# A gated delta rule whose tiles are prepared between the state steps of the tile in front

## The chip, the cores and the metric

The kernel runs on one core of a Trainium2 chip. Its engines are TensorE (PE, with its weight loads shown as PEld), VectorE (DVE), ScalarE (ACT), GpSimd (POOL) and SyncE (SP, which issues DMA). They run at the same time, each through its own program in order, and wait for one another by semaphores. The metric is the device time of one execution in microseconds (us); smaller is better.

## What is computed

One layer of an encoder over 1024 tokens: projections, a gated delta rule with 4 heads, a sparse attention that takes the top 256 keys of each query, and a mixture of experts. The change is in the delta rule and in where the top-k rounds are run. The delta rule works on chunks of 64 tokens:

```python
decay = exp(where(causal, g[..., :, None] - g[..., None, :], -inf))
kb = k * beta[..., None]
a_strict = where(strict, einsum("bnhid,bnhjd->bnhij", kb, k) * decay, 0.0)
rhs = concatenate([v * beta[..., None], kb * exp(g)[..., None]], axis=-1)
u, w = triangular_solve(a_strict + eye(CHUNK), rhs)      # split in two
qk = einsum("bnhid,bnhjd->bnhij", q, k) * decay
q_dec, k_dec = q * exp(g)[..., None], k * exp(g[..., -1:] - g)[..., None]

def step(S, inp):                                        # over the chunks
    v_new = u_c - w_c @ S
    o = q_c @ S + qk_c @ v_new
    S = S * gt + k_c.T @ v_new
    return S, o
```

Only step needs the state S. All ahead of it depends on one chunk's q, k, v, g and beta.

## The kernel before

The 1024 tokens are 8 tiles (NT) of 128, each two chunks; the four heads lie side by side in 512 columns. The stages follow each other: projections and convolutions, the delta loop over t, the attention over u = 0 to 31 (8 tiles by 4 heads, u // 4 is the tile), output projection, experts.

One turn of the delta loop, as each engine's program has it:

- Preparation. VectorE scales the turned q, k, v into kn, qn, bv, kb and qd (L1431 to L1438), takes the difference of the gates into ET (L1441, L1442), ScalarE makes its exponential (L714), VectorE masks it (L1445) and forms A and QKT from two groups of Gram products (L1449, L1451) and the first X transposed, XT (L1454, L1455). TensorE transposes kn, kb, qn and qd (L1020), ScalarE copies each out of PSUM. TensorE transposes XT (L1029) and ScalarE copies it to X. GpSimd makes kbe and kd (L508, L509), then five masked forms CT of A (L514), then the gate copy gbt of the tile to come (L503), from which TensorE makes the gate rows in bank 7 with the matrix tri.
- Solve. Five levels refine X and XT: products of CT and X (P1), a copy by ScalarE, products with XT and X, subtractions by VectorE (L1462, L1464).
- State. TensorE makes w, ScalarE copies it to wT. Then for each of the two chunks (cc): values (vn = u - w S), copied by ScalarE; outputs (o and the update of S); VectorE's update of S (L1472). At the end VectorE sums squares (L1478) and gates the output (L1479). The transposes of the next tile's q, k and v (turn_qkv, L1003) are put between these steps, three groups of four.

TensorE starts the transposes of tile t + 1 only when tile t's output has been read (s_oz_ready), and VectorE's program has the preparation of t + 1 behind L1479 of t.

The top-k of the attention is made in rounds of 8 (pick): MAX8 (L1391) and MATCH_REPLACE (L1392) over a row of scores, each waiting for the one ahead. There are 32 rounds for each of 6 tiles, 192 in all, in the order of the tiles. SPLIT deals them over VectorE's program: 106 + 44 beside the convolutions, then 6 in each turn of the delta loop (1 behind the gates, 2 behind the first XT, 1 ahead of w, 1 ahead of each state update) until they are used up, in tile 6. The last 32 belong to the last tile, whose scores have 1024 columns.

In the attention, each u runs through the reduction that adds the mask and takes the maximum (L1514), its scaling (L1517), the exponential on ScalarE (L752), transposes on TensorE (L1106), and their copies out of PSUM: groups of up to 512 columns, by turns on ScalarE and VectorE (L1502). Up to u = 15 a head has one group, so VectorE copies for every second head; from u = 16 on it has two.

## Time and profile before

| | us |
|---|---|
| runs | 2634.79, 2645.85, 2647.76 |
| median | 2645.85 |
| the profiled execution | 2640.03 |
| its span | 2638.2 |
| delta loop, first operation of tile 0 on VectorE to L1479 of tile 7 | 530.3 to 988.9 |
| attention, to the last L1524 | 998 to 1115.7 |

The profile is of one execution. TensorE is busy 87% of the span by the page (its ends are modelled), VectorE 56%, ScalarE 36%, GpSimd 23%. These are means over stages: the delta loop is 459 us of the span, and the experts behind 1500 us take most of it. TensorE's clock is granted at one of two levels, 1.2 and 2.4 GHz; the column PEclk gives its mean as a share of 2.4 GHz. A timeline row has the start, the duration, the engine, the line of the kernel, the form, the number of instructions merged into it, and in brackets the idle time before it with what ended it. A product of 128 rows and columns in this precision takes two instructions, so x8 is one product for each of four heads; a transpose takes one.

### The profile page before, as it was taken

How to read it: one execution, taken by the hardware profiler on the slowest of the kernel's cores; microseconds unless marked ns; L12 is line 12 of the kernel's file. 1: busy time of each engine (PE TensorE's matmuls, PEld its weight loads, DVE VectorE, ACT ScalarE, POOL GpSimd, SP SyncE). 2: the span in 40 equal slices, each digit the busy share in tenths (PEclk: the TensorE clock that was granted, in tenths of full speed). 3: DMA queues.
4: the chain of work that ended last, by engine and by line, in shares of the span. 5: the costliest groups of instructions: out<-in, count | busy, mean ns of one | idle time of the engine just before them, and what ended most of it. 6: DMA issues, size and time to landing. Idle time of an engine off the chain costs nothing.

```text
span 2638.2 us, 35466 instructions
## 1 busy us (share of the span) xinstructions
PE 2307.5 (87%) x12152; PEld 1682.0 (64%) x12153; DVE 1474.6 (56%) x2101; ACT 962.9 (36%) x1392; POOL 594.7 (23%) x598
## 2 busy tenths in 40 slices
PE   6979999977888877889987699999999999999991
PEld 2544444655666555624553488888898888888881
DVE  1159999766656534301462268656546665655655
ACT  2141122211111114300311367556546665655642
POOL 0000000012111110000007533333333333433343
PEclk8969999778778878999988799999999999999996
DMA  7010010000000001080251589888878888877964
GB/s 244 1 64 0 32 64 1 0 1 1 1 1 1 1 1 64 15 309 24 98 201 33 174 275 339 279 235 265 282 217 267 272 286 266 277 229 235 307 158 143
DMA packets 124048, 373.39 MB, mean 142 GB/s; under 512 B 18515, under 2 KB 24782, under 8 KB 123982
## 3 DMA queue, kind: packets, MB, share of 16 engines
q1 hardware_dynamic: 90462, 279.09, 28.0%
q0 software_dynamic: 32368, 89.24, 16.0%
q10 hardware_dynamic: 1152, 4.19, 0.4%
q8 instruction: 41, 0.67, 0.1%
q14 instruction: 25, 0.20, 0.0%
HBM read 321.28 MB, written 72.16 MB: 149 GB/s over the span
## 4 chain that ended last, share of the span: by engine, by line
PE 68%; DMA 14%; DVE 7%; issue 4%; ACT 3%; POOL 3%; ACTq 1%; PEldq 0%; SPq 0%; POOLq 0%; DVEq 0%; PEld 0%
PE psum L864 61%; DMA arena<-xn_tokens,idx_now 11%; PE psum L1224 4%; POOL dispatch L543 2%; DMA arena<-in_ada_w_dram 1%; ACT arena L598 1%; PE psum L1239 1%; DVE arena L1462 1%; DVE arena L1472 1%; PE psum L1106 1%; DVE arena L1705 1%; DVE arena L1455 0%; DMA arena<-in_w_out_dram 0%; ACT wh_d L598 0%; DVE arena L1464 0%
## 5 line engine op out<-in xcount | busy, mean ns | idle before, releaser
L864 PE MATMUL psum<-arena 128*128 128x128 f32 (+6 forms) x3728 | 1044.3, 438 | 72.8 <-ACT arena L598 31.1
L864 PEld LDWEIGHTS psum<-arena 128*128 128x128 f32 (+3 forms) x3728 | 581.5, 200 | 517.6 <-issue 399.9
L598 ACT ACTIVATE arena<-psum 128x512 f32<-128x512 f32 (+4 forms) x367 | 239.8, 654 | 738.7 <-PE psum L864 500.1
L1645 DVE TENSOR_TENSOR wl<-raw,wh 128x2048 fp32r<-128x2048 f32 x96 | 216.6, 2283 | 85.0 <-ACT wh L598 85.0
L1681 DVE SCALAR_TENSOR_TENSOR arena<-arena,psum 128x128 f32<-128x128 f32 x204 | 70.4, 346 | 272.2 <-ACT arena L832 271.2
L577 POOL DMA_INDIRECT moe_sum<-arena,idx_out x104 | 181.6, 1746 | 148.8 <-ACT arena L598 72.0
L864 PE MATMUL psum<-wl,xT_high 128*128 128x256 f32 x1632 | 212.3, 283 | 0.0
L864 PEld LDWEIGHTS psum<-wl,xT_high 128*128 128x128 f32 x1632 | 203.2, 192 | 0.0
L572 POOL TENSOR_TENSOR idx_out<-arena,idx_zero 128x1 int32<-128x1 int32 x104 | 94.1, 905 | 427.7 <-DMA moe_sum<-arena,idx_out 427.7
L598 ACT ACTIVATE wh<-raw 128x2048 fp32r<-128x2048 f32 x96 | 180.0, 1912 | 4.5 <-DMA moe_sum<-arena 4.5
L1391 DVE MAX8 m<-arena 128x8 f32<-128x384 f32 (+5 forms) x192 | 171.5, 893 | 5.7
L1392 DVE MATCH_REPLACE8 arena<-m,arena 128x384 f32<-128x384 f32 (+5 forms) x192 | 168.0, 875 | 0.0
L832 ACT ACTIVATE arena<-psum 128x128 f32<-128x128 f32 x204 | 56.7, 278 | 278.2 <-PE psum L864 278.2
L1645 DVE TENSOR_TENSOR xT_low<-psum,xT_high 128x1024 fp32r<-128x1024 f32 x103 | 126.1, 1225 | 56.8 <-ACT xT_high L598 56.8
L1224 PE MATMUL psum<-ident,arena 128*128 128x128 f32 x824 | 121.2, 276 | 36.6 <-DMA arena<-xn_tokens,idx_now 36.2
L1645 DVE TENSOR_TENSOR wl<-raw,wh_gu 128x2048 fp32r<-128x2048 f32 x64 | 146.1, 2282 | 0.0
L864 PE MATMUL psum<-wh_gu,xT_high 128*128 128x256 f32 x912 | 121.4, 286 | 14.8 <-ACT wh_d L598 10.8
L565 POOL DMA_INDIRECT arena<-xn_tokens,idx_now x104 | 108.1, 1039 | 112.4 <-issue 65.5
L864 PE MATMUL psum<-wl,hT_high 128*128 128x512 f32 x408 | 127.8, 394 | 0.0
L864 PEld LDWEIGHTS psum<-wh_gu,xT_high 128*128 128x128 f32 x912 | 114.3, 191 | 19.6 <-issue 17.1
L1224 PEld LDWEIGHTS psum<-ident,arena 128*128 128x128 f32 x824 | 95.0, 141 | 44.0 <-DMA arena<-xn_tokens,idx_now 43.9
L598 ACT ACTIVATE wh_gu<-raw 128x2048 fp32r<-128x2048 f32 x64 | 118.8, 1911 | 0.0
(300 smaller groups left out, 2828.9 us busy)
## 6 DMA issues: line engine op xcount, KB each, us to landing
raw<-in_exp_w_gate_dram SPq DMA_DIRECT2D x64, 1024.0 KB, 7.3
raw<-in_exp_w_up_dram SPq DMA_DIRECT2D x64, 1024.0 KB, 9.4
raw<-in_exp_w_down_dram SPq DMA_DIRECT2D x64, 1024.0 KB, 13.5
arena<-in_ada_w_dram SPq DMA_DIRECT2D x12, 2048.0 KB, 8.6
arena<-in_w_in_dram SPq DMA_DIRECT2D x5, 2048.0 KB, 7.8
arena<-in_x_dram SPq DMA_DIRECT2D x16, 512.0 KB, 12.4
arena<-in_w_out_dram SPq DMA_DIRECT2D x2, 2048.0 KB, 10.8
x_rows<-arena SPq DMA_DIRECT2D x8, 512.0 KB, 12.0
```

The source lines that it names most:

```text
L543: pool.indirect_dma_start(table_dram, bass.IndirectOffsetOnAxis(dest_i[:, j:j + 1], 0), pay[:, 2 * j:2 * j + 2], None).then_inc(s_slots_ou ...
L565: pool.indirect_dma_start(xg, None, xn_dram, bass.IndirectOffsetOnAxis(idx_now[i][:, 0:1], 0), bounds_check=T - 1, oob_is_err=False).then_ ...
L572: pool.tensor_tensor(idx_out[i][:, 0:1], tbl[:, bass.ds((pair * 2 + i) * 2, 1)], idx_zero[:, 0:1], ALU.add).then_inc(s_idx_s, 1)
L577: pool.indirect_dma_start(acc_dram, bass.IndirectOffsetOnAxis(idx_out[i][:, 0:1], 0), ysb[:, i * D:(i + 1) * D], None, compute_op=ALU.add) ...
L598: return act.activation(out_, in_, ACT.Copy, **kw)
L832: act.activation(sge[:, f * P:(f + 1) * P], bank(BGU[f])[:, 0:P], ACT.Silu).then_inc(s_silu_done, 1)
L864: return pe.matmul(out_, lhsT, rhs, start=first, stop=last)
L1224: ins = pe.transpose(bank(0, 2)[:, k * P:(k + 1) * P], xg[:, k * P:(k + 1) * P], ident[:, :])
L1391: link(dve.max(m8[:, :], sc))
L1392: link(dve.match_replace(sc, m8[:, :], sc, TAKEN))
L1645: return tt(out_, x_, high.bitcast(F32), ALU.subtract)
L1681: stt(out=hme[:, k * P:(k + 1) * P], in0=sge[:, k * P:(k + 1) * P], scalar=tf[:, bass.ds((b0 + b) * 2 + 5, 1)], in1=bank(BGU[k])[:, P:2 * ...
```

## The change

Everything of tile t + 1 that needs no state is made between the state steps of tile t. The order in TensorE's program is written out by hand: solve(t), the twelve transposes of turn_qkv(t + 1), w, values of chunk 0, one group of the four key and query transposes (turn_k), outputs of chunk 0, two groups, values of chunk 1, the last group and the Gram products for A (gram 0), outputs of chunk 1, the transpose of XT (turn_first) and the Gram products for QKT (gram 1). The gate rows of t + 1 stand in the first level of solve(t). solve(t + 1) waits for X, for QKT (at_ready), and for the output and state of tile t.

VectorE has gate_decay and rows of t + 1 ahead of the first state update, first_solve of t + 1 between the two, and QKT (queries) behind L1479. ScalarE's and GpSimd's programs follow. XT, bv, kbe, kd, qdT and QKT get a second buffer; A takes the place of kbT. The PSUM banks are dealt anew: the transposes go to banks 1, 2, 0, 1 in place of 3 to 6, X to bank 1, the Gram products to 2 and 0.

The top-k rounds are dealt anew too: in each turn of the delta loop two ahead of the first state update and one behind it; none behind the gates, XT or the solve. The last tile has only the two. The rest, PICKS_BESIDE = 1 ahead of each reduction from u = 2 on, stand in the attention.

```diff
-SPLIT = {"before conv": [106] + [4] * 11, "first": 2, "gates": 1, "w": 1, "state": 1}
+PICKS_BESIDE = 1
+SPLIT = {"before conv": [106] + [4] * 11, "rows": 2, "solve": 1}
...
-        (kn, qn, bv, kb, kbe, kd, qd, knT, kbT, qnT, qdT, gbt, ET, AT, QKT) = [dn(i) for i in range(15)]
+        (kn, qn, kb, qd, knT, kbT, qnT, gbt, ET, bv0, kbe0, kd0, qdT0, QKT0, bv1) = [dn(i) for i in range(15)]
+        AT = kbT
...
+        XT1, QKT1 = at(R_PAN + 28, HALF), at(R_PAN + 30, HALF)
+        kbe1, kd1, qdT1 = pre[0][:, 0:HALF], pre[1][:, 0:HALF], at(R_PAN + 22, HALF)
+        XT, bv, kbe, kd, qdT, QKT = (XT0, XT1), (bv0, bv1), (kbe0, kbe1), (kd0, kd1), (qdT0, qdT1), (QKT0, QKT1)
...
-                if t:
-                    pool.wait_ge(s_w_full, t)
-                    pool.wait_ge(s_ods_full, 2 * t)
-                pool.tensor_tensor(heads(kbe), heads(kn), per_head(gates[:, 7, col]), ALU.mult).then_inc(s_pool_k, 1)
-                pool.tensor_tensor(heads(kd), heads(kn), per_head(gates[:, 4, col]), ALU.mult).then_inc(s_pool_k, 1)
-                pool.wait_ge(s_at_ready, 2 * (t + 1))
+                if t >= 2:
+                    pool.wait_ge(s_w_full, t - 1)
+                    pool.wait_ge(s_ods_full, 2 * (t - 1))
+                pool.tensor_tensor(heads(kbe[t % 2]), heads(kn), per_head(gates[:, 7, col]), ALU.mult).then_inc(s_pool_k, 1)
+                pool.tensor_tensor(heads(kd[t % 2]), heads(kn), per_head(gates[:, 4, col]), ALU.mult).then_inc(s_pool_k, 1)
+                pool.wait_ge(s_at_ready, 2 * t + 1)
...
+            def turned(t, i):
+                act.wait_ge(s_t_full, 4 * t + i + 1)
+                if i == 1 and t:
+                    act.wait_ge(s_ct_ready, 5 * t)
+                copy((knT, kbT, qnT, qdT[t % 2])[i], bank((1, 2, 0, 1)[i])).then_inc(s_t_act, 1)
...
+                if more:
+                    decay_exp(t + 1)
                 act.wait_ge(s_w_full, t + 1)
                 copy(wT, bank(6)).then_inc(s_w_ready, 1)
-                for cc in range(2):
-                    R = slice(cc * CHUNK, (cc + 1) * CHUNK)
-                    act.wait_ge(s_vn_full, 2 * t + cc + 1)
-                    copy(vn[R, :], bank(7)[R, :]).then_inc(s_vn_ready, 1)
+                vn_rows(t, 0)
+                if more:
+                    for i in range(3):
+                        turned(t + 1, i)
+                vn_rows(t, 1)
+                if more:
+                    turned(t + 1, 3)
                 act.wait_ge(s_ods_full, 2 * (t + 1))
                 if t:
                     act.wait_ge(s_oz_ready, t)
                 act.activation(osq, bank(3), ACT.Square).then_inc(s_o_sq, 1)
+                if more:
+                    first_x(t + 1)
...
+            def turn_qkv(t):
+                for i in (1, 0, 2):
+                    for h in range(H):
+                        ins = pe.transpose(bank(i)[:, HSL(h)], qkvT[:, 4 * i + h, TILE(t)], ident[:, :])
+                    ins.then_inc(s_qkv_full, 1)
...
+            def turn_k(t, i):
+                pe.wait_ge(s_kk_full, 4 * t + i + 1)
+                if i == 3:
+                    pe.wait_ge(s_t_act, 4 * t + 1)
+                for h in range(H):
+                    ins = pe.transpose(bank((1, 2, 0, 1)[i])[:, HSL(h)], (kn, kb, qn, qd)[i][:, HSL(h)], ident[:, :])
+                ins.then_inc(s_t_full, 1)
+
+            def gram(t, i):
+                pe.wait_ge(s_t_act, 4 * t + i + 2)
+                for h in range(H):
+                    ins = mm(bank((2, 0)[i])[:, HSL(h)], knT[:, HSL(h)], (kbT, qnT)[i][:, HSL(h)], True, True)
+                ins.then_inc(s_p_kk, 1)
+
+            def turn_first(t):
+                pe.wait_ge(s_t_act, 4 * t + 4)
+                pe.wait_ge(s_xt1_ready, t + 1)
+                for h in range(H):
+                    ins = pe.transpose(bank(1)[:, HSL(h)], XT[t % 2][:, HSL(h)], ident[:, :])
+                ins.then_inc(s_x1_full, 1)
+
+            def solve(t):
+                x_t = XT[t % 2]
+                pe.wait_ge(s_x1_ready, t + 1)
+                pe.wait_ge(s_at_ready, 2 * t + 2)
                 if t:
                     pe.wait_ge(s_oz_ready, t)
                     pe.wait_ge(s_o_sq, t)
-                for i, src in enumerate((kn, kb, qn, qd)):
-                    pe.wait_ge(s_kk_full, 4 * t + i + 1)
-                    for h in range(H):
-                        ins = pe.transpose(bank(3 + i)[:, HSL(h)], src[:, HSL(h)], ident[:, :])
-                    ins.then_inc(s_t_full, 1)
-                pe.wait_ge(s_t_act, 4 * t + 4)
-                for i, (l_, r_) in enumerate(((knT, kbT), (knT, qnT))):
-                    for h in range(H):
-                        ins = mm(bank(i)[:, HSL(h)], l_[:, HSL(h)], r_[:, HSL(h)], True, True)
-                    ins.then_inc(s_p_kk, 1)
-                pe.wait_ge(s_xt1_ready, t + 1)
-                for h in range(H):
-                    ins = pe.transpose(bank(2)[:, HSL(h)], XT[:, HSL(h)], ident[:, :])
-                ins.then_inc(s_x1_full, 1)
-                pe.wait_ge(s_x1_ready, t + 1)
+                    pe.wait_ge(s_s_ready, 2 * t)
...
+                    if l == 0 and t + 1 < NT:
+                        gate_rows(t + 1)
...
+            for t in range(NT):
+                more = t + 1 < NT
+                solve(t)
+                if more:
+                    turn_qkv(t + 1)
                 pe.wait_ge(s_pool_k, 2 * (t + 1))
...
+                if more:
+                    pe.wait_ge(s_dd_ready, t + 2)
+                values(t, 0)
+                if more:
+                    turn_k(t + 1, 0)
+                outputs(t, 0)
+                if more:
+                    turn_k(t + 1, 1)
+                    turn_k(t + 1, 2)
+                values(t, 1)
+                if more:
+                    turn_k(t + 1, 3)
+                    gram(t + 1, 0)
+                outputs(t, 1)
+                if more:
+                    turn_first(t + 1)
+                    gram(t + 1, 1)
...
-                pick(SPLIT["w"])
...
+                if more:
+                    gate_decay(t + 1)
+                    rows(t + 1)
+                pick(SPLIT["rows"])
+                state(t, 0)
+                if more:
+                    pick(SPLIT["solve"])
+                    first_solve(t + 1)
+                state(t, 1)
...
+                if more:
+                    queries(t + 1)
...
+                if 2 <= u < NT * H:
+                    left = ROUNDS * len(SEL_TILES) - picked[0]
+                    pick(min(left, PICKS_BESIDE) if u < (NT - 1) * H else left)
```

TensorE's program, from the second state step of tile 0 to the solve of tile 1, before (arena is the big SBUF buffer that holds nearly all tiles):

```order
L1003 MATMUL psum<-ident,arena 128x128 x4
L864 MATMUL psum<-arena 64x128 x8
L1003 MATMUL psum<-ident,arena 128x128 x4
L864 MATMUL psum<-arena 64x128 x8
L864 MATMUL psum<-arena 128x128 x4
L864 MATMUL psum<-tri,arena 128x128 x4
L1020 MATMUL psum<-ident,arena 128x128 x16
L864 MATMUL psum<-arena 128x128 x8
L1029 MATMUL psum<-ident,arena 128x128 x4
L864 MATMUL psum<-arena 128x128 x60
```

The same engine now, from the end of the solve of tile 0 to the outputs of its second chunk:

```order
L1033 MATMUL psum<-ident,arena 128x128 x12
L893 MATMUL psum<-arena 128x128 x4
L893 MATMUL psum<-arena 64x128 x8
L1047 MATMUL psum<-ident,arena 128x128 x4
L893 MATMUL psum<-arena 64x128 x8
L893 MATMUL psum<-arena 128x128 x4
L1047 MATMUL psum<-ident,arena 128x128 x8
L893 MATMUL psum<-arena 64x128 x8
L1047 MATMUL psum<-ident,arena 128x128 x4
L893 MATMUL psum<-arena 128x128 x4
L893 MATMUL psum<-arena 64x128 x8
L893 MATMUL psum<-arena 128x128 x4
```

The sixteen transposes L1020 of before, in one piece behind the state, stand as L1047 in three pieces between the state steps; the transposes of q, k and v (L1003, now L1033) have moved from three places to one ahead of w.

VectorE's program in the attention, u = 1 to 3, before:

```order
L1502 COPY arena<-psum 128x128
L1514 ISA arena,st<-psum,arena 128x128
L1514 ISA st 128x1
L1517 TENSOR_SCALAR st<-st 128x1
L1514 ISA arena,st<-psum,arena 128x128
L1514 ISA st 128x1
L1517 TENSOR_SCALAR st<-st 128x1
```

And now:

```order
L1591 COPY arena<-psum 128x128
L1463 MAX m<-arena 128x8
L1464 MATCH_REPLACE arena<-m,arena 128x1024
L1606 ISA arena,st<-psum,arena 128x128
L1606 ISA st 128x1
L1609 TENSOR_SCALAR st<-st 128x1
L1463 MAX m<-arena 128x8
L1464 MATCH_REPLACE arena<-m,arena 128x1024
L1606 ISA arena,st<-psum,arena 128x128
L1606 ISA st 128x1
L1609 TENSOR_SCALAR st<-st 128x1
```

A round of 1024 columns stands ahead of each reduction (L1514, now L1606), nineteen times, up to u = 20.

## Rows read from the trace of the kernel before

**Rows 1.** Timeline, ScalarE, copies of X: start us, us, engine, line, form, idle before, releaser.

```profile
544.41 0.60 ACT L598 ACTIVATE arena<-psum 128x512 f32<-128x512 f32 x1 [5.72 <-PE psum L1029]
...
833.17 0.60 ACT L598 ACTIVATE arena<-psum 128x512 f32<-128x512 f32 x1 [6.13 <-PE psum L1029]
...
886.06 0.60 ACT L598 ACTIVATE arena<-psum 128x512 f32<-128x512 f32 x1 [6.87 <-PE psum L1029]
...
941.88 0.60 ACT L598 ACTIVATE arena<-psum 128x512 f32<-128x512 f32 x1 [5.46 <-PE psum L1029]
```

**Rows 2.** Timeline, TensorE, state steps of tile 5, same columns.

```profile
851.54 1.16 PE L864 MATMUL psum<-arena 128*128 128x128 f32 x8 [0.51 <-DVE arena L1462]
853.38 2.96 PE L864 MATMUL psum<-arena 64*64 64x128 f32 x16 [0.69 <-ACT arena L598]
856.27 0.66 PE L1003 MATMUL psum<-ident,arena 128*128 128x128 f32 x4
857.02 4.04 PE L864 MATMUL psum<-arena 128*64 128x128 f32 x24
...
862.35 2.96 PE L864 MATMUL psum<-arena 64*64 64x128 f32 x16 [0.70 <-DVE arena L1472]
...
865.99 4.04 PE L864 MATMUL psum<-arena 128*64 128x128 f32 x24
```

**Rows 3.** Timeline, VectorE, preparation of tile 5.

```profile
818.87 0.69 DVE L1478 TENSOR_REDUCE st<-arena 128x4 f32<-128x512 f32 x1
...
824.38 0.68 DVE L1441 TENSOR_TENSOR arena<-psum,gates 128x512 f32<-128x512 f32 x1
...
825.44 1.22 DVE L1391 MAX8 m<-arena 128x8 f32<-128x1024 f32 x1
...
828.01 0.69 DVE L1445 TENSOR_TENSOR arena<-arena,tri 128x512 f32<-128x512 f32 x1
...
830.79 1.63 DVE L1455 TENSOR_TENSOR arena<-ident,arena 128x512 f32<-128x512 f32 x1
```

**Rows 4.** Timeline, GpSimd, masks of tile 5 and the next gate copy.

```profile
830.11 7.15 POOL L514 TENSOR_TENSOR arena<-arena 128x512 f32<-128x512 f32 x5 [6.19 <-DVE arena L1451]
837.19 0.61 POOL L503 COPY arena<-gates 128x512 f32<-128x512 f32 x1
```

**Rows 5.** Windows: second steps of tiles 5, 6, 7, then preparation; third from last: TensorE's clock.

```profile
862.30:871.30 9.00, 8.67 (x52) 5.38 (x52) 3.64 (x8) 1.19 (x2) 0.00 (x0) 1.00 0.00 0
...
915.80:928.20 12.40, 12.30 (x50) 7.59 (x51) 4.36 (x9) 1.19 (x2) 0.00 (x0) 0.61 0.00 0
...
973.70:987.60 13.90, 12.00 (x40) 6.36 (x40) 1.10 (x4) 1.74 (x3) 0.00 (x0) 0.50 0.00 1
...
822.00:826.00 4.00, 3.79 (x16) 3.14 (x16) 3.97 (x5) 1.87 (x4) 1.91 (x2) 0.50 0.01 4
826.00:833.00 7.00, 2.58 (x20) 2.28 (x20) 6.83 (x9) 1.04 (x2) 2.89 (x2) 0.97 0.00 0
```

**Rows 6.** Timeline, TensorE, tile 3 at the low clock.

```profile
747.67 5.00 PE L864 MATMUL psum<-arena 64*64 64x128 f32 x16 [0.24 <-DVE arena L1472]
...
753.65 7.01 PE L864 MATMUL psum<-arena 128*64 128x128 f32 x24
```

**Rows 7.** Attention: VectorE's waits for L1502 (total us, times, longest), then timeline rows.

```profile
DVE arena L1502 <- PE psum L1106: 59.1, 24, 3.9
...
1001.80 0.29 DVE L1502 COPY arena<-psum 128x128 f32<-128x128 f32 x1 [2.32 <-PE psum L1106]
...
1028.81 0.69 DVE L1514 CUSTOM_DVE_ANT_0 arena<-psum,arena 128x512 f32<-128x512 f32 x1
...
1029.74 0.71 ACT L752 ACTIVATE arena<-arena,st 128x512 f32<-128x512 f32 x1
...
1039.49 0.69 DVE L1502 COPY arena<-psum 128x512 f32<-128x512 f32 x1 [2.91 <-PE psum L1106]
...
1058.44 0.42 DVE L1502 COPY arena<-psum 128x256 f32<-128x256 f32 x1 [1.04 <-PE psum L1106]
```

More of the change, by code:

```diff
@@ new lines, in outputs @@
+            def outputs(t, cc):
+                R = slice(cc * CHUNK, (cc + 1) * CHUNK)
+                pe.wait_ge(s_vn_ready, 2 * t + cc + 1)
+                for h in range(H):
+                    C = slice(h * DH + cc * CHUNK, h * DH + (cc + 1) * CHUNK)
+                    mm(bank(3)[R, HSL(h)], qdT[t % 2][:, C], S_st[:, HSL(h)], True, False)
+                    mm(bank(3)[R, HSL(h)], QKT[t % 2][R, C], vn[R, HSL(h)], False, True)
+                for h in range(H):
+                    ins = mm(bank(4 + cc)[:, HSL(h)], kd[t % 2][R, HSL(h)], vn[R, HSL(h)], True, True)
+                ins.then_inc(s_ods_full, 1)
@@ L1050, in _ @@
+            pe.wait_ge(s_nrm_ready, 1)
+            turn_qkv(0)
+            gate_rows(0)
+            for i in range(4):
+                turn_k(0, i)
+            gram(0, 0)
+            turn_first(0)
+            gram(0, 1)
+            for t in range(NT):
+                more = t + 1 < NT
+                solve(t)
+                if more:
+                    turn_qkv(t + 1)
                 pe.wait_ge(s_pool_k, 2 * (t + 1))
                 for h in range(H):
-                    ins = mm(bank(6)[:, HSL(h)], kbe[:, HSL(h)], XT[:, HSL(h)], True, True)
+                    ins = mm(bank(6)[:, HSL(h)], kbe[t % 2][:, HSL(h)], XT[t % 2][:, HSL(h)], True, True)
@@ L1446, in _, with queries, state @@
                 dve.wait_ge(s_p_kk, 2 * t + 1)
[L1447 to L1456 removed]
+                tt(AT, bank(2), ET, ALU.mult).then_inc(s_at_ready, 1)
+                dve.wait_ge(s_at_ready, 2 * t + 1)
+                link(tt(heads(XT[t % 2]), heads(AT), each_head(lvl[0]), ALU.mult))
+                tt(heads(XT[t % 2]), each_head(ident[:, :]), heads(XT[t % 2]), ALU.subtract).then_inc(s_xt1_ready, 1)
+            def queries(t):
+                dve.wait_ge(s_p_kk, 2 * t + 2)
+                tt(QKT[t % 2], bank(0), ET, ALU.mult).then_inc(s_at_ready, 1)
+            def state(t, cc):
+                dve.wait_ge(s_ods_full, 2 * t + cc + 1)
+                for h in range(H):
+                    gcol = t * H + h
+                    ins = stt(out=S_st[:, HSL(h)], in0=S_st[:, HSL(h)], scalar=gates[:, 5 + cc, gcol:gcol + 1],
+                              in1=bank(4 + cc)[:, HSL(h)], op0=ALU.mult, op1=ALU.add)
+                ins.then_inc(s_s_ready, 1)
+                dve.wait_ge(s_s_ready, 2 * t + cc + 1)
+            gate_decay(0)
+            rows(0)
+            first_solve(0)
+            queries(0)
+            for t in range(NT):
+                more = t + 1 < NT
+                x_t = XT[t % 2]
                 dve.wait_ge(s_x1_ready, t + 1)
```

105 lines of the change are left out of this document (39 added, 66 removed).

## Prediction

> **What bounds the kernel now.** I read the periods of the delta loop first, then the path through one of its tiles, then the clock, then the stage behind the loop, where some of the moved work reappears.
>
> The loop makes eight tiles. From the copy of X that opens the solve of tile 0 to the same copy of tile 7 are 941.88 - 544.41 = 397.5 us, 56.8 a tile [rows 1]. Tile 5 had TensorE at full clock nearly throughout: 886.06 - 833.17 = 52.9 us. Its path has three legs:
>
> - solve: from X copied, 833.8, to the first matmul of w, 851.54: 17.7 us [rows 1, 2].
> - state: w at 851.54, values at 853.38, outputs at 857.02, the state on VectorE, values again at 862.35, outputs 865.99 to 870.03 [rows 2], VectorE's state (1.15): 19.7 us, to 871.2.
> - preparation of the next tile, which starts only there. In the one ahead of tile 5, VectorE runs from 818.87 (L1478) to 832.4 (end of L1455), and X is ready at 833.8 [rows 1, 3]: 14.9 us.
>
> Three chains in series; the change lays the third beside the second.
>
> **The new cycle, at full clock.** I lay the pieces out from the end of the solve, called 0:
>
> 1. Three groups of four transposes (turn_qkv) now stand ahead of w: 3 x 0.66 = 2.0 [rows 2]. Before, they hid in waits for ScalarE and for the state. w, 1.16, ends at 3.15. Its copy and the handovers take 853.38 - 851.54 - 1.16 = 0.7: values at 3.85. ScalarE's exponential of the next decay now stands ahead of that copy, but VectorE's gate difference takes 1.1 (824.38 to 825.44 [rows 3]), so both lie beside the transposes.
> 2. Values 2.96, the copy of vn 0.7 (with a group of 0.66 in it), outputs 4.04: 11.55. State and handovers took 862.35 - 857.02 - 4.04 = 1.3; the two groups that now stand there need the same. 12.85.
> 3. Values and the copy of vn, 3.65, with a group in it. Then four Gram products before the second outputs, with nothing to hide behind: 1.05 (the w row less its tail). Outputs 4.04: 21.6.
> 4. State with its handover 1.25, L1478 and L1479 1.2 (0.69 is L1478 [rows 3]; in a row they overlap a little), then the next tile's QKT, 0.7 like L1445 of the same shape [rows 3], for which the next solve waits by name. X's transpose and copy run beside these. Next solve: 24.8.
>
> VectorE's load fits. First step: gates 1.1, the five operations from L1431 to L1438 4.3 (824.38 - 818.87 less the 1.2 of the two ahead), two picks of 2.57 (825.44 to 828.01) [rows 3] make 10.5 of the 11.55; a third would be late by 1.5. Second: the pick ends at 16.6, the Gram product at 17.6, A and the first X take 0.7 + 0.7 + 1.63 and end at 20.7, before 21.6.
>
> The solve: before, VectorE's two picks which stand behind L1455, blocked its first level by about 1.2 (an estimate: their end, 832.4 + 5.1, against X ready at 833.8 and 2.4 for the level's first half), which goes. In their place four gate products stand in that level. They need GpSimd's copy, 0.6, which is behind five masks of 7.15 [rows 4]: masks from 18.3 to 25.45, copy to 26.05, gates to 27.25, against 26.0 at which TensorE could go on: 1.3 late. The solve keeps its 17.8. Cycle: 24.8 + 17.8 + 0.3 for new handovers = **42.9 us**, 10.0 less than tile 5's 52.9.
>
> Against the mean of 56.8 the gain is 13.9 x 7 = 97 if the clock always stays up. The first preparation loses its pick and its masks no longer wait for QKT: about 2. The last tile has nothing to overlap. Together **-99 us** at full clock.
>
> **The clock.** The second step took 12.4 us in tile 6, at a granted clock of 0.61, and 9.0 in tile 5, at 1.00 [rows 5]. The fall comes some time after the solve, when TensorE runs products with 64 rows or columns. At the low level (1.2 GHz) values cost 5.00 and outputs 7.01 [rows 6], at 2.4 GHz 2.96 and 4.04: a factor of 1.7. The new order breaks these stretches with full-width work. What stays unbroken is 0.7 of nothing and 2.96 of values behind w. If the clock falls there and stays down to the end of the section, 17.7 us of TensorE's work (all of the above but turn_qkv and w) stretch by 0.7: 12.4. Bounds: none of seven boundaries, or all. I take 2.5 of seven: the tile whose steps held is the nearest in density, and the weakest place is still there: **+31 us**.
>
> From 822 to 826 TensorE ran sixteen transposes and nothing else, at 0.50; from 826 on it was granted 0.97 [rows 5]. So here the clock rose behind transposes alone. The Trainium skill (TensorE: Matmul & The Clock Gate, Part 4) says that transposes do not count as work for the clock; by that rule the added groups hold nothing, and the time would be that of the second rival below. The trace disagrees.
>
> **What the picks cost behind the loop.** Of 192 rounds the loop took 42 and now takes 8 x 2 + 7 = 23. The other 19, on 1024 columns, go to the attention, one ahead of each reduction L1514 for u = 2 to 20: 49 us of VectorE. It idles there (59.1 us ahead of L1502 alone [rows 7]), but this is the latency of its own chain: reduction, exponential, transposes, copy, and the next reduction behind the copy. Up to u = 15 two heads share one such chain. At 512 columns: two picks 5.14, two reductions of 0.93 (1028.81 to 1029.74), exponential 0.71, transposes 0.66 with two handovers of 0.1, copy 0.6: 9.2. At 128 columns each of the five pieces is up to 0.4 shorter (L1502 0.29 instead of 0.69 [rows 7]): 7.4. Seven pairs at 8.3 on average: 58, before 1039.49 - 1001.80 = 37.7. For u = 16 to 20 each head has its own copy: 0.2 + 2.57 + 1.05 + 1.0 + 0.9 = 5.7, five are 28.5, before 1058.44 - 1039.49 = 19.0. Sum: 20.5 + 9.5 = 30, and 3 for a low clock while TensorE idles: **+33 us**. Bounds: 0, if all hid, and 49. I take the chain's value, since nothing in it can run beside the pick on VectorE.
>
> **Sum.** -99 + 31 + 33 = -35. The profiled execution took 2640.03 (span 2638.2), 5.8 below the median of 2645.85 and inside the runs' 2634.79 to 2647.76. Forecast: 2640 - 35 = **2605 us**.
>
> **Rivals.**
>
> - The clock holds at every boundary. For it: tile 5, and more full-width work than there. Against: the stretch behind w. -99 + 33: 2574.
> - The added groups don't hold the clock, and it falls behind the first outputs as it mostly does now. The second step's 10.2 us of TensorE work stretch by 7, the tail by 1.5: cycle 51.4. -7 x 5.4 - 2 + 33 = -7: 2633. For it: seven of eight second steps are low now, the last of them at 0.50 from end to end [rows 5]. Against: the transposes' row above.
> - Slower: the clock is low from w on at all seven. 20.8 us of TensorE work cost 14.6 more: cycle 57.5. The loop gains nothing (+5 - 2) and the picks' 33 remain: 2676. The change is a loss from a cycle of 56.8 - (33 - 2)/7 = 52.4 us upward. For it: the low clock comes now with these very products. Against: it would have to fall earlier than in most tiles now, with denser work.
> - The picks hide in the attention. For it: VectorE's waits there. Against: each stands ahead of the reduction on which its head waits. At 2.5 low boundaries -68: 2572.
>
> **How the numbers follow.** One to four low boundaries (2586 to 2624), the forecast: 0.56. All high: 0.14. Falls as now: 0.13. All low: 0.08. Hidden picks: 0.05. Picks at their full 49 (2621): 0.04. The range, 2572 to 2640, leaves out the slower case and a little at both ends. A measurement of this kernel tells about 0.5% (13 us) from no change; faster by more than that 0.75, within it 0.15, slower 0.10.
>
> **What would show it.** Copies of X 42.9 us apart where the clock is 1.00 and some 12 more where it falls, 47.4 on average. turn_qkv between solve and w, 2.0 us. VectorE waiting for the outputs in both steps, not the reverse. The next solve right behind QKT, and in its first level a wait for the gate copy. In the attention every second head's copy 7.4 to 9.2 us after the last up to u = 15. A mean cycle over 50, or an attention longer by under 20 or over 45, would make the forecast wrong.

## The result and the profile after

| | before | after | after, run again |
|---|---|---|---|
| executions, us | 2621 to 2648 (4) | 2561, 2563, 2607, 2613 | 2574 to 2587 (5) |
| median | 2640.3 | 2584.9 | 2584.2 (before in those rounds: 2636.6) |
| ratio to before, 95% interval | | 0.972 (0.966 to 0.978) | 0.979 (0.976 to 0.982) |

The changed kernel is faster by 52 to 74 us; the forecast was 35. The first ratio leaves out the executions of 2607 and 2613 us, whose granted clock was lower over the whole (0.918 against 0.94) and of which no trace was kept; the second has all five, and is the steadier figure. The profiled executions took 2561.18 us (span 2559.3) and 2582.76 (span 2580.9).

The spans by stage. A tile is counted from the end of one solve (VectorE's last subtraction) to the end of the next, an attention stretch between VectorE's copies of transposes, the last one up to the last scaling of the output (L1524 before):

| stage, us | before | after | after again | change, and change again | forecast |
|---|---|---|---|---|---|
| to the end of the first solve | 563.5 | 553.4 | 552.9 | -10.1, -10.6 | -2 |
| seven tiles | 396.8 | 298.3 | 313.3 | -98.5, -83.5 | -66 |
| last state steps, to the first copy | 41.5 | 38.9 | 43.2 | -2.6, +1.7 | 0 |
| attention up to u = 20 | 56.6 | 90.6 | 92.8 | +34.0, +36.2 | +33 |
| attention behind that | 56.6 | 56.6 | 57.9 | 0, +1.3 | 0 |
| the rest | 1523.2 | 1521.5 | 1520.8 | -1.7, -2.4 | 0 |
| sum | 2638.2 | 2559.3 | 2580.9 | -78.9, -57.3 | -35 |

So the attention came as reckoned, and the loop gained 18 to 33 us more. The 10 us in the first row are no part of the change: over all profiled kernels here that point lies between 549.6 and 564.2, with either order of the loop.

One tile of the changed kernel, at full clock: the timeline of TensorE (start us, us, engine, line, form, idle before and releaser), which answers to [rows 2]; the first row is the start of the solve, the last that of the next.

```profile
535.55 1.13 PE L893 MATMUL psum<-arena 128*128 128x128 f32 x8 [0.83 <-issue]
537.18 1.16 PE L893 MATMUL psum<-tri,arena 128*128 128x128 f32 x8 [0.50 <-POOL arena L508]
...
553.41 1.53 PE L1033 MATMUL psum<-ident,arena 128*128 128x128 f32 x12 [0.52 <-DVE arena L1554]
554.78 1.06 PE L893 MATMUL psum<-arena 128*128 128x128 f32 x8
556.52 2.96 PE L893 MATMUL psum<-arena 64*64 64x128 f32 x16 [0.69 <-ACT arena L603]
...
560.16 4.04 PE L893 MATMUL psum<-arena 128*64 128x128 f32 x24
564.13 1.09 PE L1047 MATMUL psum<-ident,arena 128*128 128x128 f32 x8
565.50 2.96 PE L893 MATMUL psum<-arena 64*64 64x128 f32 x16 [0.27 <-DVE arena L1537]
...
568.88 5.03 PE L893 MATMUL psum<-arena 128*128 128x128 f32 x32
573.84 0.65 PE L1060 MATMUL psum<-ident,arena 128*128 128x128 f32 x4
...
577.09 1.13 PE L893 MATMUL psum<-arena 128*128 128x128 f32 x8 [1.70 <-DVE arena L1531]
```

The three preparatory groups (L1033) stand between solve and w, the others (L1047) between the state steps, the Gram product inside the 5.03 us in front of the second outputs. The solve starts behind QKT (L1531), and its first level waits for GpSimd's gate copy (L508). From start to start 41.5 us.

VectorE in the same tile: waits for the outputs stand ahead of both states (L1537), and one for the Gram product ahead of A (L1524), so its preparation and its picks (L1463) have room.

```profile
562.29 1.07 DVE L1464 MATCH_REPLACE8 arena<-m,arena 128x896 f32<-128x896 f32 x1
564.32 1.12 DVE L1537 SCALAR_TENSOR_TENSOR arena<-arena,gates,psum 128x128 f32<-128x128 f32 x4 [0.96 <-PE psum L893]
...
570.04 0.69 DVE L1524 TENSOR_TENSOR arena<-psum,arena 128x512 f32<-128x512 f32 x1 [1.56 <-PE psum L893]
...
573.94 1.12 DVE L1537 SCALAR_TENSOR_TENSOR arena<-arena,gates,psum 128x128 f32<-128x128 f32 x4 [0.81 <-PE psum L893]
575.10 0.69 DVE L1568 TENSOR_REDUCE st<-arena 128x4 f32<-128x512 f32 x1
...
576.30 0.68 DVE L1531 TENSOR_TENSOR arena<-psum,arena 128x512 f32<-128x512 f32 x1
```

Windows of single tiles of the changed kernel (third from last: TensorE's granted clock), which answer to [rows 5]; the last two rows cut the last of these tiles: first values, then the next 17 us.

```profile
596.30:637.70 41.40, 37.10 (x256) 28.44 (x256) 26.81 (x50) 9.70 (x20) 10.16 (x8) 1.00 0.01 1
637.70:679.00 41.30, 37.10 (x256) 28.44 (x256) 26.75 (x49) 9.70 (x20) 10.16 (x8) 1.00 0.00 1
679.00:727.30 48.30, 44.34 (x256) 32.69 (x256) 28.07 (x53) 9.81 (x20) 10.16 (x8) 0.82 0.00 1
...
682.10:685.10 3.00, 2.90 (x16) 1.53 (x16) 3.00 (x3) 0.04 (x1) 1.88 (x2) 0.96 0.00 0
685.10:702.00 16.90, 16.90 (x64) 10.57 (x63) 9.16 (x16) 3.57 (x6) 0.00 (x0) 0.50 0.00 0
```

A tile is 41.3 us at 1.00, the last of the seven 40.1. The passage from one solve to the next is called a boundary below, as in the prediction, and it is said to fall when TensorE drops there to the low level (1.2 GHz) for 17 us or more. One of seven fell, for 17 us from the end of the first values on, and took 48.3; two tiles had the low level for a short time in their solve only and took 43.0 at 0.96. Run again, two fell, one for 34 us and one for 27:

```profile
720.20:774.20 54.00, 51.32 (x256) 38.14 (x256) 27.68 (x49) 9.84 (x20) 10.15 (x8) 0.68 0.00 1
774.20:815.50 41.30, 37.09 (x256) 28.44 (x256) 27.55 (x50) 9.71 (x20) 10.15 (x8) 1.00 0.00 1
815.50:866.20 50.70, 47.92 (x248) 34.80 (x248) 27.72 (x50) 9.84 (x20) 9.59 (x7) 0.73 0.00 1
```

The attention, timeline of VectorE, which answers to [rows 7]: the first copy, the pick that follows it, the copies of u = 15 and u = 20.

```profile
890.65 0.29 DVE L1591 COPY arena<-psum 128x128 f32<-128x128 f32 x1 [2.18 <-PE psum L1178]
890.86 1.22 DVE L1463 MAX8 m<-arena 128x8 f32<-128x1024 f32 x1
...
951.71 0.69 DVE L1591 COPY arena<-psum 128x512 f32<-128x512 f32 x1 [1.60 <-PE psum L1178]
...
981.25 0.42 DVE L1591 COPY arena<-psum 128x256 f32<-128x256 f32 x1 [1.20 <-PE psum L1178]
```

### The profile page after: what moved, and what is told of

The parts are those of the page before. It is cut to its first block, busy times and chain, and to the rows that moved or that the text cites. A ratio compares the mean times of both kernels' runs of the same rounds, so it can differ in the third digit from the quotient of the medians.

```text
span 2559.3 us, 35480 instructions
## 1 busy us (share of the span) xinstructions
PE 2258.9 (88%) x12152; PEld 1643.5 (64%) x12153; DVE 1474.2 (58%) x2101; ACT 962.6 (38%) x1392; POOL 592.9 (23%) x598
## 4 chain that ended last, share of the span: by engine, by line
PE 66%; DMA 14%; DVE 7%; POOL 5%; issue 4%; ACT 3%; ACTq 1%; PEldq 0%; SPq 0%; POOLq 0%; DVEq 0%; PEld 0%
PE psum L893 59%; DMA arena<-xn_tokens,idx_now 11%; PE psum L1296 4%; POOL dispatch L548 2%; POOL arena L519 2%; DMA arena<-in_ada_w_dram 2%; DVE arena L1464 1%; PE psum L1311 1%; ACT arena L603 1%; DVE m L1463 1%; ACT wh L603 1%; PE psum L1178 1%; DVE arena L1554 1%; ACTq L851 1%; DVE arena L1797 1%
## 5 line engine op out<-in xcount | busy, mean ns | idle before, releaser
L893 PE MATMUL psum<-arena 128*128 128x128 f32 (+6 forms) x3728 | 1021.8, 430 | 66.4 <-ACT arena L603 20.1
L893 PEld LDWEIGHTS psum<-arena 128*128 128x128 f32 (+3 forms) x3728 | 565.7, 193 | 497.4 <-issue 405.7
L1463 DVE MAX8 m<-arena 128x8 f32<-128x384 f32 (+5 forms) x192 | 171.4, 892 | 5.3
L1737 DVE TENSOR_TENSOR xT_low<-psum,xT_high 128x1024 fp32r<-128x1024 f32 x103 | 126.1, 1225 | 56.7 <-ACT xT_high L603 56.7
```

Source lines behind the costliest of these rows:

```text
L893: return pe.matmul(out_, lhsT, rhs, start=first, stop=last)
L1463: link(dve.max(m8[:, :], sc))
L1737: return tt(out_, x_, high.bitcast(F32), ALU.subtract)
```

## The experiments

Twelve kernels ran. Ratios are to the kernel before of the same rounds (medians 2633 to 2637 us).

**The changed kernel again.**

> The changed kernel itself, five more rounds. Its four executions took 2561 to 2613 us at mean granted clocks of 0.941 to 0.918. Theory (the boundary between two tiles falls to the low clock or not, 12.4 us each, by how its products happen to lie): executions spread over steps between about 2550 (none of seven low) and 2640 (all seven), and the profiled one has as many low boundaries as its time above 2550 divided by 12.4. Rival (something outside the delta loop differs): the loop takes the same in every execution, 357 us from the first copy of X to the first copy of the attention's transposes, and the spread is elsewhere.

Median 2584.2. Of the 22 us between the two profiled executions 15 are in the loop, 313.3 against 298.3 us for the same seven tiles, by falls of the clock; the other tiles keep 41.3 to 41.5, but for one of 43.0 at 0.96. A fall is no fixed 12.4: the one of 17 us cost 6.9, that of 27 us 10.5, that of 34 us 12.7.

**The remaining picks in one block ahead of the attention.**

```diff
+            pick(ROUNDS * len(SEL_TILES) - picked[0])
             dve.wait_ge(s_ont_full, NT)
```

> The 19 remaining rounds of the selection taken out of the attention and put in one block ahead of it, behind the last normalisation, so that nothing but their place changes. Theory (in the attention a round is on the chain of its head, and costs 34 us in all): the attention up to u = 20 returns from 90.6 to 56.6 us, the block costs 19 x 2.57 = 49 us less some 3 us in which VectorE waited there anyway; net +12 us, about 2573 against 2561. Rival (rounds in the attention are hidden and its length comes from the lower clock there): the attention keeps 85 us or more and the kernel is 40 us slower. Second rival (they cost their full length there): no difference.

2583.7 us, ratio 0.978 (0.974 to 0.981). By time it can't be told from the changed kernel, since three boundaries fell in the profiled execution (tiles of 54.0, 48.2 and 47.0 us). By stage it can: the attention up to u = 20 is back at 55.6 us (92.8 run again), and the stretch ahead of it grew from 43.2 to 85.8. Both stages together are 5 us longer than in the changed kernel run again and 12 longer than in its first profiled execution, where 12 was expected. The picks cost the attention 34 to 37 of their 49 us; they neither hide nor cost their full length.

**The clock held in the kernel before.**

```diff
+            def hold(t, b, n):
+                for i in range(n):
+                    h = i % H
+                    pe.transpose(bank(b)[:, HSL(h)], qkvT[:, h, TILE(t)], ident[:, :])
...
                     pe.wait_ge(s_o_sq, t)
+                hold(t, 3, 8)
...
                 ins.then_inc(s_w_full, 1)
+                hold(t, 3, 6)
...
                         turn_qkv(t + 1, 1)
+                    if cc == 0:
+                        hold(t, 5, 6)
```

> The kernel before, with its order untouched, and 20 more full-width transposes a tile on TensorE where it waits: 6 behind w, 6 behind the transposes ahead of the second state step, 8 ahead of the first transpose of the preparation, all into banks that are overwritten next. Theory (transposes hold the clock as products do): the second steps stay mostly at 1.00 and a tile takes 53 to 54 us instead of 56.8, so 15 to 25 us faster than before. Rival (transposes do not count for the clock): second steps at 0.50 as before, the time the same or up to 5 us longer.

> As the run with 20 more transposes a tile in the kernel before, but the same 20 pieces as products of the same operands and width. Theory (both kinds hold the clock): the same time as with the transposes, 15 to 25 us faster than before. Rival (only products count): this one is 15 to 25 us faster and the one with transposes is not. Third case (the gain of the change is overlap alone, the clock falls for another reason): neither is faster.

With transposes 2611.1 us, ratio 0.990 (0.986 to 0.993); with products 2613.7, 0.991 (0.988 to 0.994). Windows of two tiles with the transposes:

```profile
666.60:720.10 53.50, 43.30 (x276) 33.34 (x276) 34.94 (x58) 9.62 (x20) 10.19 (x8) 0.94 0.00 1
720.10:773.10 53.00, 42.66 (x276) 32.47 (x276) 34.90 (x59) 9.62 (x20) 10.18 (x8) 0.94 0.00 1
```

The clock is 0.90 to 0.97 a tile where it was 0.70 to 0.90, and the seven tiles take 372 us with transposes and 380 with products (a product of this type is two instructions in the trace, a transpose one). Work that computes nothing made the kernel 25 us faster. So transposes hold the clock here. The Trainium skill (TensorE: Matmul & The Clock Gate, Part 4) says that transpose mode does not count as busy in the same way. By that rule the first of the two would have been as slow as before, and the measurement decides against it here.

The pair also bounds the clock's share of the gain. The low level costs the kernel before at least these 25 us in its loop, and it still costs the changed kernel 10 us in one profiled execution and 25 in the other. So of the 98 and 84 us that the loop gained, about 15 and none are clock (an estimate from these differences), and some 83 are the new order together with the moved picks.

**The weak stretch behind w filled.**

```diff
                 ins.then_inc(s_w_full, 1)
+                for h in (0, 1, 2, 3, 0, 1):
+                    pe.transpose(bank(3)[:, HSL(h)], qkvT[:, h, TILE(t)], ident[:, :])
                 pe.wait_ge(s_w_ready, t + 1)
```

> The changed kernel with six more full-width transposes a tile, between w and the first values, where TensorE waits 0.7 us for the copy of w and nothing is queued; they go into the bank of the outputs, which is overwritten next. Theory (of the clock term what is left, 9 to 24 us an execution, comes from the weak stretch behind w): no boundary falls for 17 us or more, all seven tiles take 41.4 to 42.0 us, and the five executions lie within 8 us of each other around 2565 to 2575. Rival (the falls have another origin, such as the second step or the phase in which a tile meets the clock's steps): one to three boundaries a run still fall, and the executions spread over 15 us or more around 2584.

2564.8 us (2559 to 2574), ratio 0.972 (0.968 to 0.975), 20 us less than the changed kernel run again, but no less than its two faster executions of the first set (2561 and 2563, ratio 0.972). The tiles decide. The seven take 291.7 us, against 298.3 and 313.3: 43.0, 41.4, 41.3, 41.6, 43.0, 41.3, 40.2. Timeline behind a solve, and one window:

```profile
598.66 1.53 PE L1033 MATMUL psum<-ident,arena 128*128 128x128 f32 x12 [0.52 <-DVE arena L1556]
600.03 1.06 PE L893 MATMUL psum<-arena 128*128 128x128 f32 x8
600.92 0.82 PE L1134 MATMUL psum<-ident,arena 128*128 128x128 f32 x6
```

```profile
640.00:681.30 41.30, 37.75 (x262) 29.06 (x262) 26.78 (x49) 9.70 (x20) 10.16 (x8) 1.00 0.00 1
```

The six cost nothing, and no fall of 17 us is left; the two tiles of 43.0 are at 0.96, as in the changed kernel. The executions lie within 15 us of each other, not within 8 as expected: as much as in the changed kernel run again (13). Other stages have a part in that: the profiled execution, the slowest of the six, has 1531 us behind the attention, the changed kernel's have 1521. In the four profiled executions with the changed loop as it is, every fall of 17 us or more, seven at 28 boundaries, began 5.5 to 5.8 us behind the end of the solve, where the first values end. With the six transposes none is left at seven boundaries, and none at the 14 of the two later kernels that keep them and the picks' place in the loop (the two waits cut, and the best version). That was the place.

**The overlap on TensorE undone.**

```diff
                 vn_rows(t, 0)
-                if more:
-                    for i in range(3):
-                        turned(t + 1, i)
                 vn_rows(t, 1)
                 if more:
-                    turned(t + 1, 3)
+                    for i in range(4):
+                        turned(t + 1, i)
...
-                if more:
-                    turn_k(t + 1, 0)
                 outputs(t, 0)
-                if more:
-                    turn_k(t + 1, 1)
-                    turn_k(t + 1, 2)
                 values(t, 1)
-                if more:
-                    turn_k(t + 1, 3)
-                    gram(t + 1, 0)
                 outputs(t, 1)
                 if more:
+                    for i in range(4):
+                        turn_k(t + 1, i)
+                    gram(t + 1, 0)
```

> The changed kernel with one part undone: TensorE's four groups of transposes and the first Gram product of the next tile stand behind the second outputs again, and ScalarE's four copies behind the second copy of vn. Buffers, banks, VectorE's order and the picks stay. Theory (the gain of the change is the preparation lying beside the state steps): transposes, copies, Gram, A, the first X and its copy, some 10 us, follow the second outputs in series where 3.2 us follow now: a tile of 48 to 49 us at full clock, 50 us slower than the changed kernel, and with bare state steps the clock falls in most second steps again, 15 to 25 us more. Rival (the rows on VectorE alone make the gain, not TensorE's order): a tile of 43 us. Second rival (the clock does not depend on the groups between the steps): 48 to 49 us a tile in all seven.

2656.4 us, ratio 1.009 (1.005 to 1.012): slower than the kernel before. Most tiles take 54.7 us, with 17 to 31 of them at the low clock; 48 to 49 at full clock were expected, and no tile had that:

```profile
627.40 7.00 PE L891 MATMUL psum<-arena 128*64 128x128 f32 x24 [0.68 <-ACT arena L603]
634.33 3.29 PE L1045 MATMUL psum<-ident,arena 128*128 128x128 f32 x16
637.46 1.06 PE L891 MATMUL psum<-arena 128*128 128x128 f32 x8
641.85 1.09 PE L1058 MATMUL psum<-ident,arena 128*128 128x128 f32 x4 [3.34 <-DVE arena L1520]
...
645.48 2.04 PE L891 MATMUL psum<-arena 128*128 128x128 f32 x8 [0.83 <-issue]
```

From the end of the second outputs (634.4) to the next solve (645.5) are 11.1 us instead of 3.2. That is 8 of the 13 us by which a tile is longer than 41.3; the other 5, and a part of the 8, are the low clock. Of the loop's gain of 84 to 98 us 11 are left (385 us against 397). So nearly all of it hangs on TensorE's order, and the doubled buffers and VectorE's order alone bring little. Without it the picks' 34 us turn the change into a loss.

**The picks dealt anew in the kernel before**, nothing else.

```diff
-SPLIT = {"before conv": [106] + [4] * 11, "first": 2, "gates": 1, "w": 1, "state": 1}
+SPLIT = {"before conv": [106] + [4] * 11, "first": 0, "gates": 0, "w": 1, "state": 1}
...
-            pick(ROUNDS * len(SEL_TILES) - picked[0])
...
+                if 2 <= u < NT * H:
+                    left = ROUNDS * len(SEL_TILES) - picked[0]
+                    pick(min(left, 1) if u < (NT - 1) * H else left)
```

> The kernel before with the other half of the change alone: three rounds of the selection a tile in the loop instead of six (none of those that stood in the preparation and in the solve), and the 18 that are left one by one ahead of the reductions of heads 2 to 19. Theory: the preparation loses one of 2.57 us behind the gates less the 0.7 us of the exponential, the solve's first level 1.2 us: 3 us a tile, 22 in all; the attention is 32 us longer; 10 us slower than before, about 2647. Rival (the picks in the loop were all hidden): 32 us slower. Second rival (the picks in the loop cost more than was reckoned, 5 us a tile): no slower than before.

2694.3 us, ratio 1.020 (1.015 to 1.025). The attention is 36.5 us longer (32 were expected), but the loop, from which three picks a tile were taken, is not 22 us shorter but 33 longer: all seven tiles take 61.4 us. Window, then timeline of its state steps:

```profile
677.20:738.60 61.40, 52.39 (x256) 38.36 (x256) 26.87 (x49) 9.72 (x20) 10.15 (x8) 0.69 0.00 1
```

```profile
621.81 7.01 PE L864 MATMUL psum<-arena 128*64 128x128 f32 x24
...
630.10 5.00 PE L864 MATMUL psum<-arena 64*64 64x128 f32 x16 [0.24 <-DVE arena L1472]
...
636.08 7.01 PE L864 MATMUL psum<-arena 128*64 128x128 f32 x24
```

Both steps run at the low clock, the first from the end of its values on; VectorE's own work fell from 34.9 to 26.9 us a tile. None of the three theories has this. The kernel before shows the same in one tile of seven, the one of [rows 6]: 62.4 us at 0.70.

```profile
733.30:795.70 62.40, 52.17 (x256) 38.00 (x256) 34.90 (x58) 9.73 (x20) 10.18 (x8) 0.70 0.00 1
```

The next run asks whether it is the clock alone.

**The same with the clock held**: the kernel before with these picks and with the 20 transposes of the run above.

> The kernel before with fewer picks in the loop (which gave 61.4 us a tile in place of 56.7, 37.5 of them at the low clock in each tile) and the 20 more full-width transposes a tile that held the clock in the kernel before. Theory (removing the picks saved its 3 us of work, and the loss was the clock alone, which now fell in the first state step and stayed low into the next solve): with the clock held a tile takes 50 to 51 us, against 53.2 with the same transposes and all picks; the loop is 355 us, the kernel 2611 + 32 - 20 = about 2623. Rival (the picks' removal itself lengthens the tile, by another wait): 57 us a tile or more at whatever clock.

2625.4 us, ratio 0.998 (0.994 to 1.001). Each tile but the first takes 51.2 us at 0.97, against 53.2 with all picks: the removal saves 2 us a tile, 13 in the loop, where it was reckoned at 3, and what it lost was the clock. By this some 70 of the 83 us above are the order itself (an estimate).

```profile
659.90:711.10 51.20, 41.99 (x276) 32.13 (x276) 26.86 (x50) 9.60 (x20) 10.16 (x8) 0.97 0.00 1
```

**Two waits of the cycle cut** (the changed kernel with the six transposes behind w).

```diff
-                dve.tensor_reduce(st[:, 1, 32 + t * H:32 + (t + 1) * H], heads(osq), AX.X, ALU.add)
                 tt(zg[:, t, :], bank(3), zg[:, t, :], ALU.mult).then_inc(s_oz_ready, 1)
                 if more:
                     queries(t + 1)
+                dve.tensor_reduce(st[:, 1, 32 + t * H:32 + (t + 1) * H], heads(osq), AX.X, ALU.add).then_inc(s_red, 1)
...
-                    if l == 0 and t + 1 < NT:
+                    if l == 1 and t + 1 < NT:
                         gate_rows(t + 1)
```

What needs the sum of squares (ScalarE's next squares, its square root, one DMA) waits for the new semaphore s_red.

> The changed kernel with the six transposes behind w, and two waits of its cycle cut: the product with z and the next queries' decay stand ahead of the sum of squares on VectorE (0.6 us less ahead of the next solve), and TensorE's gate products stand in the solve's second level instead of its first (GpSimd's copy ends 0.3 to 0.5 us too late for the first). Theory (both are on the chain of the cycle): 41.3 becomes 40.3 to 40.4 us a tile, 7 us in all, about 2558 against 2565. Rival (one of them only hides the other, since the solve also waits for its masks): 0.5 us a tile or nothing.

2552.9 us, ratio 0.971 (0.965 to 0.976). Six tiles are 40.5 us and the last 39.6, at 1.00 throughout: 0.9 us less each at full clock, 6 of the 12 us between the medians; with the two tiles of 43.0, which are gone too, the loop is 9 us shorter. The solve's wait behind QKT is 1.11 us instead of 1.70, and none for the gate copy is left:

```profile
622.67 4.76 PE L893 MATMUL psum<-arena 128*128 128x128 f32 x32 [1.11 <-DVE arena L1533]
```

**A third pick ahead of the first state** (with the six transposes).

```diff
-SPLIT = {"before conv": [106] + [4] * 11, "rows": 2, "solve": 1}
+SPLIT = {"before conv": [106] + [4] * 11, "rows": 3, "solve": 1}
```

> The changed kernel with the six transposes behind w, and three rounds instead of two ahead of the first state update: 31 in the loop, 11 in the attention. Theory (VectorE waits 0.95 us there, so a third round of 2.4 to 2.57 makes the state late by 1.5): a tile 42.8 us, the loop 10 us longer, the attention 8 x 1.8 = 14 us shorter, 4 us faster than with two. Rival (the state's delay is absorbed by the wait for the Gram product behind it): a tile stays at 41.3 and it is 14 us faster. Second rival (late outputs also bring the clock down): a boundary or two fall and it is no faster.

2577.9 us, ratio 0.979 (0.973 to 0.985), 13 us slower than with two. The state starts right behind the pick with no wait ahead of it (window of a tile, then VectorE's rows behind the solve's end at 602.0):

```profile
602.00:646.30 44.30, 39.30 (x262) 30.32 (x262) 29.02 (x53) 9.70 (x20) 10.16 (x8) 0.96 0.00 1
```

```profile
613.25 1.08 DVE L1466 MATCH_REPLACE8 arena<-m,arena 128x896 f32<-128x896 f32 x1
614.36 1.12 DVE L1539 SCALAR_TENSOR_TENSOR arena<-arena,gates,psum 128x128 f32<-128x128 f32 x4
```

The clock is low for a time in every tile (0.82 to 0.96, tiles of 44.3 to 49.4 us): the loop loses 35 us, the attention gains 11. This is the second rival. VectorE's load fits with two picks and not with three, as the prediction had reckoned: the state starts 12.4 us behind the solve instead of 11.0 and is 1.4 late (1.5 forecast), which with the clock cost 5 us a tile.

**The picks of the attention behind the scaled maximum**, for u = 9 to 27.

```diff
-                if 2 <= u < NT * H:
-                    left = ROUNDS * len(SEL_TILES) - picked[0]
-                    pick(min(left, PICKS_BESIDE) if u < (NT - 1) * H else left)
...
                     ts(st[:, 1, u:u + 1], st[:, 0, u:u + 1], -SM_SCALE, None, ALU.mult).then_inc(s_mx_ready, 1)
+                    if 9 <= u < (NT - 1) * H:
+                        left = ROUNDS * len(SEL_TILES) - picked[0]
+                        pick(min(left, PICKS_BESIDE) if u < (NT - 1) * H - 1 else left)
```

> The changed kernel with the 19 rounds of the attention in another place: one behind the scaled maximum of heads 9 to 27 instead of ahead of the reduction of heads 2 to 20. Theory (a round costs what VectorE does not wait anyway; behind the maximum it waits 1.1 to 1.9 us for the transposes at heads up to 20 and 2.6 to 3.1 us from 21 on): heads 1 to 8 return to their pace of before, heads 9 to 20 cost 1 to 1.4 us each, the rest nothing; 34 us become 10 to 16, so 2560 to 2566 against 2584. Rival (a round costs its full 2.57 wherever it stands): no difference to the changed kernel.

2549.0 us, ratio 0.965 (0.960 to 0.970). The loop is that of the changed kernel tile by tile (298.4 us). The attention takes 64.4 us up to u = 20 and 57.4 behind, so the picks cost 8.6 us instead of 34. The twelve up to u = 20 cost 0.65 us each and the seven beyond 0.1, where the nineteen cost 1.8 each ahead of the reduction: the place and the later heads both count. Together it is 25 us by stage; the median is 35 below that of the changed kernel run again, and the rest of that is not resolved by stage.

**A version that beats both**: the six transposes, the two waits cut, 14 picks behind the maxima of u = 14 to 27, and the others where VectorE waits in and behind the last tile.

```diff
...
-                pick(SPLIT["rows"])
+                pick(SPLIT["rows"] if more else 3)
                 state(t, 0)
...
                     first_solve(t + 1)
+                else:
+                    pick(3)
                 state(t, 1)
...
+            pick(1)
             dve.wait_ge(s_ont_full, NT)
...
```

> A version meant to beat both: the changed kernel with the six transposes behind w, the two waits of the cycle cut, one more round ahead of the last tile's first state update, three ahead of its second and one behind the last normalisation (VectorE waits 4.5, 9 to 13 and 2.7 us there), and the remaining 14 one by one behind the scaled maximum of heads 14 to 27. Theory: against the run with the transposes alone the attention costs 5 instead of 34 us, the cycle saves 7, about 2530; ratio to the kernel before 0.960. Rival (the tail of the loop becomes late by the added rounds, or the clock falls in the faster attention): 2540 to 2550.

2518.8 us (2513 to 2539), ratio 0.958 (0.953 to 0.962): 115 us less than before and 65 less than the changed kernel run again; about 2530 were expected. The profiled execution is the slowest of the six (2539). All tiles are 40.5 us (the last 39.6) and the picks cost the attention 5 us. In the last tile the second state still waits behind its three picks:

```profile
866.00 1.21 DVE L1466 MATCH_REPLACE8 arena<-m,arena 128x1024 f32<-128x1024 f32 x1
872.30 1.12 DVE L1539 SCALAR_TENSOR_TENSOR arena<-arena,gates,psum 128x128 f32<-128x128 f32 x4 [5.10 <-PE psum L893]
```

## Why the prediction was right in its kind and wrong in its size

The mechanism came as forecast: the preparation now lies beside the state steps, VectorE waits for the outputs in both steps, the next solve starts right behind QKT, and the moved picks cost their chain. But the kernel gained 52 to 74 us instead of 35, since two terms of the sum were priced too high: the loss to the clock above all, and the cycle.

- **The cycle at full clock** was put at 42.9 us and is 41.3 to 41.5. Start of the state steps to the next solve: 24.8 forecast, 23.7 measured. Twelve transposes in a row take 1.4 instead of three times 0.66, which was the time of a group alone; the second values, the Gram product and the second outputs take 8.4 instead of 8.7; the 0.3 for new handovers did not exist. The solve's 17.8 came out, and so did the wait for the late gate copy, though it is 0.3 to 0.5 and not 1.3 us, since the masks start earlier. With the last tile at 40.1, seven tiles: 12 us too much.
- **The clock** is the step that failed: +31, as 2.5 boundaries of 12.4. Measured 10 us in one execution and 25 in the other, above six tiles of 41.35 and one of 40.15. In four profiled executions seven of 28 boundaries fell, 1.75 a run, at 9.1 us on average. The place was right, as the run with the six transposes shows, and so was the price of a fall that lasts to the end of the section (12.7); that more than half of the falls end after 17 us was not seen. This is 6 to 21 us too much. The 2.5 itself was chosen between bounds and not worked out, so it is luck that the measured counts (one, two, three and one) lie near it.
- **The picks** were put at +33 and cost 34 and 36; the chain, 20.5 to u = 15 and 9.5 beyond, was 23.4 and 10.6 in the first profiled execution, 4 us more together. The forecast had added 3 for the low clock; whether the clock is the cause is not shown.
- **Outside**: the 10 us ahead of the first solve, of which 2 were forecast, belong to the executions compared.
- **Sum**, against the first profiled execution: -35 - 12 - 21 - 8 = -76, near the measured -79, with the last 3 from the stages behind the loop. Against the second, -35 - 12 - 6 - 9 = -62, and with 4 for a longer attention and tail -58; -57 was measured.
- **The rivals**: with one and two boundaries low the two profiled executions belong to the forecast's own case, at its lower end (2586), from which the cycle's 12 us lead to less. The clock that holds everywhere (2574) did not occur in the changed kernel; it is the run with the six transposes (2565). The kind of loss that the slower rival had in mind, the low clock from the first values on in all tiles, is real: it is what the picks' half alone did to the kernel before. In the changed kernel it came at a quarter of the boundaries, and with TensorE's order undone 17 to 31 us of every tile were low. That the denser order keeps it away fits these runs, but why it came in all seven tiles there is not shown.

The forecast range, 2572 to 2640, holds the medians and not the first profiled execution.

## What to carry over

Lay a state-free chain beside a serial one on the engine that both use, and price what it displaces separately: here 34 of 98 us came back through work moved to another stage, and places behind the value that others wait for, at heads with longer waits, made it 9. Where a stretch of narrow products follows a wait, try to fill the wait with full-width work, even if it computes nothing: here it gained 25 us in the kernel before, and 7 and 22 us in the loop of the changed one, by the two profiled executions. Price a group that will stand in a dense row by the row's pitch, not by the time of a group alone.

## What the runs showed of the hardware that was not expected

- Taking work off VectorE made a loop slower by 33 us through TensorE's clock: 61.4 us a tile at 0.69 instead of 56.7 at 0.70 to 0.90, and 51.2 at 0.97 when 20 transposes a tile were added. Why all seven tiles settled on the same bad pattern is not shown.
- Transposes held the clock here as well as products: 25 us gained with 20 of the one, 23 with 20 of the other.
- The low level, once entered behind the first values, lasted 17 us in four of seven cases, and 27 or 34 in the other three, with the same instructions. What decides that, and which boundaries fall, is not shown.
